# Where the expert rows stand between the heads and the routing of one block

## The chip, the cores and the metric

The kernel runs on one core of a Trainium2 chip. The metric is the device time of one execution in microseconds: the median of three runs before the change is 5131.2 us (5123.02 to 5132.25).

## The reference, cut to what matters

One inference step of a two-layer trunk over one block of 128 context tokens and four blocks of 128 latent tokens. Each layer projects the tokens, runs four kinds of head groups, merges them and then runs a product-key expert layer (PEER). What stands around the change is this:

```
def merge_groups(outs, g, w_out):                 # end of the mixer
    o = rms_norm(concat(outs) in 4 groups of 256, g)
    return o @ w_out                              # 1024 x 1024
x  = layer_norm(alpha * x + g1 * merge_groups(...), ln1_g, ln1_b)
h  = x * (1 + sc2) + sh2                          # input of the experts
q  = (h @ peer_w_q).reshape(128, 8, 2, 128)       # routing
s  = q . peer_sub_keys                            # 16 score rows of 128
top 16 of each, top 16 of their 256 sums -> eid (128 x 8 x 16), gate
act = gelu(sum_d peer_u[eid] * h)                 # "u" rows
out = sum_k gate * act * peer_v[eid]              # "v" rows
x  = layer_norm(alpha * x + g2 * out, ln2_g, ln2_b)
```

Each token picks 8 x 16 experts; each expert is one row of `peer_u` and one of `peer_v`, 1024 floats.

## The kernel before, in words

**Steps.** The program is a sequence of steps, each a block of instruction streams for the five engines with a barrier behind it. `step_attend_route(L, b, ..., E)` runs the heads of token block b of layer L, its output projection, its first layer norm and its routing. In the same step the experts of an earlier block, `E`, are worked off beside it. There are ten such steps: one without experts, two in which E holds 4 expert heads, one with 5, and six with all 8. The last six are the long ones, some 437 us each.

**Rows.** An expert row is one gather: 128 experts of 1024 floats (512 KB), one per token, by an indirect DMA that GpSimd issues (L502) into a ring of 16 slots, 8 in `ring` and 8 in `W`. A "u" row is multiplied with the tokens' input and summed by VectorE (L603, one instruction). A "v" row is weighted and added up: every second one by VectorE (L613), the others by TensorE with a diagonal matrix that ScalarE makes (L545, L571, 4 matmul instructions). In 8 rows of an 8-head step there are thus 6 rows of VectorE and 2 of TensorE. GpSimd may gather row r only when row r-16 has been used (L494 to L501).

**Who stands where.** Each engine has its own program order, and `rows(share)` puts the rows up to `share`/256 of all rows at that place of the order. With 8 heads a share is a row number; with 4 heads it is halved, with 5 heads multiplied by 0.625. On GpSimd `rows(share)` gathers up to 16 rows beyond it. `SHARES` (L66) holds, by the number of heads, the rows per attention head, four places `TAIL[0..3]` counted from the end of the heads `A_END`, and the rows per routing stage. `A_END` is 108 with 8 heads, row 42 with 4 heads and row 37 with 5.

**The stretch of the change**, between the last head and the first sort of the routing. VectorE (L1363 to L1394): rows to `A_END`; four sums of squares (L1372) and the mean (L1375); wait for GpSimd's root (L1297); scaling (L1379, `on_done`); rows to `TAIL[1]`; wait for the projection (L1384); two operations; rows to `TAIL[2]`; statistics of the layer norm and wait for a second root (L1301, released into L409); three operations of the norm and two of the modulation (L1391, `x2_done`); rows to `TAIL[3]` and to `ROUTE[3]`, then wait for the scores (L1399). `ROUTE[0..3]` are 156, 164, 172, 180 with 8 heads.

TensorE (L1181 to L1228): transposes of the heads' output (L1184), rows to `TAIL[0]`, first half of the projection (L1190), rows to `TAIL[1]`, second half, rows to `TAIL[3]`, wait for `x2_done`, transposes of the expert input (L1198), the four pieces of the query projection (L1210) with two TensorE rows in each piece, then the scores (L1224). ScalarE copies the transposes to `hT` (L1262, L1267), the queries and the scores (L1272, L1277). SyncE waits for `x2_done` at L1133 and then issues the store of `x2` and the weight pieces `w_q`, 2 MB each, two of them at once and each further one when a piece has been used (L1135 to L1139).

GpSimd (L1295 to L1303): gathers to `A_END` + 16, first root, gathers to `TAIL[2]` + 16, second root, then the rest.

Of the kernel before, what the change touches and what calls it, by code (L numbers as in the profile page):

```python
# [63 lines left out]


SHARES = {  # L66
# [3 lines left out]
}  # L70

# [56 lines left out]
def build(nc, a):  # L128
    es = ExitStack()
    with es:  # L130
# [177 lines left out]
        var_done = sem("var_done")  # L308
        rstd_done = sem("rstd_done")
# [26 lines left out]
        xnew_done = sem("xnew_done")  # L336
# [62 lines left out]
        def of_block(ap, b):  # L399
            return ap[ds(b, 1), :, :].rearrange("b p n -> (b p) n")  # L400

        def layer_norm(link, dve, x, g, b_, out, stats, agg, var, rs, var_sem, pow_sem, pow_n):

            for i in range(2):
                link(dve.bn_stats(stats[:, i, :], x[:, i * 512:(i + 1) * 512]))
            link(dve.bn_aggr(agg[:, :], stats[:, :, :].rearrange("p a n -> p (a n)")))
            dve.tensor_scalar_add(var, agg[:, 1:2], EPS).then_inc(var_sem, 1)
            dve.wait_ge(pow_sem, pow_n)
            link(dve.tensor_scalar(x, x, agg[:, 0:1], rs, ALU.subtract, ALU.mult))  # L409
            link(dve.tensor_tensor(x, x, g, ALU.mult))  # L410
            return dve.tensor_tensor(out, x, b_, ALU.add)  # L411
# [643 lines left out]
        def step_attend_route(L, b, context, weights, E):  # L1055
# [6 lines left out]
            HEAD_SHARE, tail, q_share, route_share = SHARES[E.heads if E is not None else PH]  # L1062
# [41 lines left out]
            with nc.Block() as block:  # L1104
# [43 lines left out]
                def _(pe):  # L1148
# [39 lines left out]
                    for c in range(2):  # L1188
                        for k in range(KD):
                            last = pe.matmul(bank(2 + c), hT[:, k, :], w_out[:, k, c * 512:(c + 1) * 512], start=(k == 0), stop=(k == KD - 1))  # L1190
                        if c == 0:
                            rows(TAIL[1])
                    last.then_inc(y_done, 1)
                    rows(TAIL[3])

                    pe.wait_ge(x2_done, 1)
                    for k in range(KD):
                        last = pe.transpose(ps[:, k * P:(k + 1) * P], ob[:, k * P:(k + 1) * P], ident[:, :])  # L1198
                    last.then_inc(x2T_done, 1)
                    pe.wait_ge(x2T_sb, 1)  # L1200

                    for i in range(Q_PIECES):
# [27 lines left out]
                @block.scalar  # L1230
                def _(act):
                    rows = experts_scalar(act, E)
                    experts_x2_to_psum(act, E)
                    for i in range(NH):
                        g, h = divmod(i, H)
                        plain = nk == 1 or g == 1
                        src = far(i, 0) if plain else sS[:, i % 2, :]
                        into = pr[:, i % 2, (nk - 1) * P:nk * P] if plain else pr[:, i % 2, 0:nk * P]
                        sc = (MLA_SCALE if g == 1 else SCALE) if plain else 1.0
                        rows(i * HEAD_SHARE)  # L1240
                        act.wait_ge(negmax, i + 1)

                        if i >= 2:
                            act.wait_ge(prT_done, i - 1)
                        if g == 2:
                            act.activation(small[:, 32 + h:33 + h], sinks[:, h:h + 1], ACT.Exp, bias=small[:, 16 + i:17 + i]).then_inc(sink_done, 1)
                        if plain and nk > 1:
                            act.activation(pr[:, i % 2, 0:lat], near(i, lat), ACT.Exp, bias=small[:, 16 + i:17 + i], scale=sc,
                                           accum_out=small[:, 32 + h:33 + h])
                        act.activation(into, src, ACT.Exp, bias=small[:, 16 + i:17 + i], scale=sc,  # L1250
                                       accum_out=small[:, 36 + i:37 + i]).then_inc(exp_done, 1)
                        act.wait_ge(prT_done, i + 1)

                        if i >= 2:
                            act.wait_ge(pv_done, i - 1)
                        if nk > 1:
                            act.copy(prT[:, i % 2, 0:lat], near(i, lat))
                        act.copy(prT[:, i % 2, (nk - 1) * P:nk * P], far(i, 1)).then_inc(prT_sb, 1)
                        rows(i * HEAD_SHARE + HEAD_MID)
                    rows(A_END)  # L1260
                    act.wait_ge(oT_done, 1)
                    act.copy(hflat, ps[:, 0:KD * P]).then_inc(oT_sb, 1)  # L1262
                    rows(TAIL[3])

                    act.wait_ge(x2_done, 1)
                    act.wait_ge(x2T_done, 1)
                    act.copy(hflat, ps[:, 0:KD * P]).then_inc(x2T_sb, 1)  # L1267
                    for i in range(Q_PIECES):
                        c = i
                        rows(before(i))  # L1270
                        act.wait_ge(q_done, i + 1)
                        act.copy(qsel[:, 4 * c:4 * c + 4, :], bank(2 + i % 2).rearrange("p (g t) -> p g t", t=P)).then_inc(q_sb, 1)  # L1272
                        rows(ROUTE[i])
                    for i in range(Q_PIECES):
                        c = i
                        act.wait_ge(sc_done, i + 1)
                        act.copy(scores[:, 4 * c:4 * c + 4, :], bank(i % 2).rearrange("p (g n) -> p g n", n=PK)).then_inc(sc_sb, 1)  # L1277
                    for i in range(4, 12):
                        rows(ROUTE[i])
                        if i == 10:  # L1280
                            act.wait_ge(cent_done, 1)
                            act.activation(fe, fe, ACT.Exp).then_inc(expf_done, 1)
                    rows(256)

                @block.gpsimd
                def _(pool):
# [3 lines left out]
                    for i in range(NH):  # L1290
# [1 line left out]
                            rows(HEAD_MID)  # L1292
                            experts_gpsimd_ended(pool, E)
                        rows(i * HEAD_SHARE)
                    rows(A_END)  # L1295
                    pool.wait_ge(var_done, 1)
                    pool.tensor_tensor(rstd[:, :], ve[:, :], neg_half[:, :], ALU.pow).then_inc(rstd_done, 1)  # L1297
                    rows(TAIL[0])
                    rows(TAIL[2])
                    pool.wait_ge(var_done, 2)  # L1300
                    pool.tensor_tensor(rstd[:, 0:1], ve[:, 0:1], neg_half[:, 0:1], ALU.pow).then_inc(rstd_done, 1)  # L1301
                    for i in range(12):
# [6 lines left out]
                def _(dve):  # L1309
# [63 lines left out]
                                                        op0=ALU.mult, op1=ALU.add, accum_out=small[:, g:g + 1])  # L1373
                    link(last)
                    dve.tensor_scalar(ve[:, :], small[:, 0:4], 1.0 / GW, EPS, ALU.mult, ALU.add).then_inc(var_done, 1)  # L1375
                    dve.wait_ge(rstd_done, 1)
                    for g in range(4):
                        o = ob[:, g * GW:(g + 1) * GW]
                        last = dve.scalar_tensor_tensor(o, o, rstd[:, g:g + 1], og_bc[:, g * GW:(g + 1) * GW], ALU.mult, ALU.mult)  # L1379
                    last.then_inc(on_done, 1)  # L1380
                    rows(TAIL[0])
                    rows(TAIL[1])
                    dve.wait_ge(y_done, 1)
                    link(dve.tensor_tensor(xa, ps[:, 2 * 512:4 * 512], bc[:, 0, :], ALU.mult))  # L1384
                    link(dve.scalar_tensor_tensor(xa, xs[:, :], ALPHA, xa, ALU.mult, ALU.add))
                    rows(TAIL[2])
                    layer_norm(link, dve, xa, bc[:, 1, :], bc[:, 2, :], xs[:, :], st12, mv, ve[:, 0:1], rstd[:, 0:1],
                               var_done, rstd_done, 2).then_inc(xnew_done, 1)
                    dve.wait_ge(xnew_done, 1)
                    link(dve.tensor_tensor(ob, xs[:, :], sc2_bc, ALU.mult))  # L1390
                    dve.tensor_tensor(ob, ob, sh2_bc, ALU.add).then_inc(x2_done, 1)  # L1391
                    rows(TAIL[3])
                    for i in range(4):
                        rows(ROUTE[i])  # L1394

# [231 lines left out]
```

## Time and profile before

| | |
|---|---|
| median of three runs | 5131.2 us |
| the profiled execution | 5136.05 us, its span 5134.2 us |
| VectorE busy | 3429.4 us, 67% of the span |
| TensorE busy | 2998.4 us, 58% |
| GpSimd busy | 2831.8 us, 55% |
| ScalarE busy | 633.6 us, 12% |
| moved by DMA | 1690 MB, mean 329 GB/s, 1353 MB of it by the gathers |

How to read it: no engine is busy for more than two thirds of the span, so the shares alone name no bound. A row of a timeline is start, duration, engine, line, operation, tiles, and in brackets the idle time before it and what ended it. A row of windows gives the busy time of each engine in a stretch, then TensorE's granted clock (1.00 is 2.4 GHz, 0.50 is 1.2 GHz), the busy share of the 16 DMA engines and GB/s. Times are from the start of the span. The step from 1391 to 1828 us is the one looked at throughout: layer 0, block 3, with 8 expert heads beside it.

### The profile page before, as it was taken

Reading aid. Unit: us, or ns where it says so; the run is one execution under the profiler, and the core shown is the slowest. Engines: PE = TensorE matmul, PEld = TensorE weight load, DVE = VectorE, ACT = ScalarE, POOL = GpSimd, SP = SyncE. Lnnn points to the kernel's source line nnn. Section 1 sums busy time; section 2 is a strip of 40 time slices with the busy share of each in tenths; the row PEclk is TensorE's granted clock in tenths of the full one; section 3 lists DMA queues with packets and bytes.
Section 4 is the critical chain, followed back from the end, with each engine's and each line's share of the span. In section 5 each row is a group of like instructions: output and inputs, shape, how many; then the busy total and the mean of one; then the engine's idle time right before and its main releaser. Section 6 shows DMA issues by size and latency. Waiting matters only on the chain. (4 is left out here: it accounts for less than half of the span.)

```text
span 5134.2 us, 34522 instructions
## 1 busy us (share of the span) xinstructions
PE 2998.4 (58%) x9560; PEld 1557.9 (30%) x9560; DVE 3429.4 (67%) x6877; ACT 633.6 (12%) x1577; POOL 2831.8 (55%) x2837
## 2 busy tenths in 40 slices
PE   7646866366366546557564577646554653664454
PEld 1333444234133223311232234423322331341111
DVE  1255667776786867773568556668686777869765
ACT  0101020120021111000111011112111101200000
POOL 1116645376566656644654465436664664765775
PEclk8778868688677768778777787777776886876667
DMA  8447789799899989989897778869998998998998
GB/s 328 164 163 249 259 326 349 278 372 387 306 401 353 365 343 357 390 320 372 318 383 272 288 244 322 308 254 404 351 373 333 360 399 305 404 355 308 378 393 336
DMA packets 439839, 1690.09 MB, mean 329 GB/s; under 512 B 53120, under 2 KB 66496, under 8 KB 427568
## 3 DMA queue, kind: packets, MB, share of 16 engines
q0 software_dynamic: 370528, 1353.39, 68.9%
q1 hardware_dynamic: 69120, 334.49, 16.7%
q8 instruction: 79, 1.29, 0.1%
q14 instruction: 112, 0.92, 0.0%
HBM read 1660.02 MB, written 33.95 MB: 330 GB/s over the span
## 5 line engine op out<-in xcount | busy, mean ns | idle before, releaser
L571 PE MATMUL ps<-ring,diag 128*128 128x512 f32 x1456 | 869.2, 742 | 829.2 <-ACT diag L545 732.0
L502 POOL DMA_INDIRECT ring<-in_peer_u,eid_s x728 | 790.4, 1086 | 528.1 <-DVE dots L603 297.2
L502 POOL DMA_INDIRECT ring<-in_peer_v,eid_s x728 | 743.3, 1021 | 429.1 <-PE ps L571 189.5
L502 POOL DMA_INDIRECT W<-in_peer_v,eid_s x552 | 570.9, 1034 | 330.5 <-issue 124.1
L571 PE MATMUL ps<-W,diag 128*128 128x512 f32 x1104 | 614.8, 695 | 228.3 <-DMA W<-in_peer_v,eid_s 156.2
L603 DVE CUSTOM_DVE_ANT_0 ring<-ring,ps 128x1024 f32<-128x1024 f32 x552 | 659.8, 1216 | 127.1 <-DMA ring<-in_peer_u,eid_s 124.6
L603 DVE CUSTOM_DVE_ANT_0 W<-W,ps 128x1024 f32<-128x1024 f32 x552 | 657.8, 1216 | 113.1 <-DMA W<-in_peer_u,eid_s 111.5
L571 PEld LDWEIGHTS ps<-ring,diag 128*128 128x128 f32 x1456 | 321.0, 235 | 1290.1 <-issue 1115.3
L502 POOL DMA_INDIRECT W<-in_peer_u,eid_s x552 | 547.8, 992 | 263.4 <-issue 126.2
L613 DVE SCALAR_TENSOR_TENSOR acc<-ring,wsel,acc 128x1024 f32<-128x1024 f32 x364 | 474.4, 1303 | 109.8 <-DMA ring<-in_peer_v,eid_s 77.2
L613 DVE SCALAR_TENSOR_TENSOR acc<-W,wsel,acc 128x1024 f32<-128x1024 f32 x276 | 355.5, 1288 | 51.0 <-DMA W<-in_peer_v,eid_s 26.1
L571 PEld LDWEIGHTS ps<-W,diag 128*128 128x128 f32 x1104 | 219.9, 212 | 536.1 <-issue 289.5
L869 PE MATMUL ps<-W,hT 128*128 128x512 f32 (+1 forms) x800 | 322.7, 565 | 30.5 <-DVE hT L999 22.0
L1210 PEld LDWEIGHTS ps<-hT,W 128*128 128x128 f32 x2560 | 298.1, 193 | 49.5 <-issue 33.6
L1210 PE MATMUL ps<-hT,W 128*128 128x128 f32 x2560 | 300.7, 277 | 19.1 <-ACT hT L1267 10.4
L545 ACT ACTIVATE diag<-ident,wsel 128x128 f32<-128x128 f32 x640 | 229.0, 398 | 670.8 <-PE ps L571 436.6
L603 DVE CUSTOM_DVE_ANT_0 ring<-ring,x2e 128x1024 f32<-128x1024 f32 x176 | 219.1, 1282 | 90.5 <-DMA ring<-in_peer_u,eid_s 89.7
L493 POOL COPY eid_s<-eid_e 128x16 uint32<-128x16 uint32 x80 | 21.4, 267 | 415.4 <-DMA eid_e<-expert_ids 335.4
L1158 PE MATMUL ps<-ktB,xs 64*128 64x512 f32 x64 | 49.3, 1130 | 321.2 <-DMA xs<-spill_state 198.9
L869 PEld LDWEIGHTS ps<-W,hT 128*128 128x128 f32 x800 | 150.8, 202 | 191.4 <-issue 166.1
L750 PE MATMUL ps<-W,condS 128*2 128x512 f32 x384 | 174.4, 615 | 48.4 <-DMA toep<-in_b_ada 48.3
L1173 PE MATMUL ps<-ident,big 128*128 128x128 f32 x504 | 104.1, 345 | 103.8 <-ACT big L1250 103.7
(212 smaller groups left out, 3194.3 us busy)
## 6 DMA issues: line engine op xcount, KB each, us to landing
W<-in_w_q SPq DMA_DIRECT2D x40, 2048.0 KB
W<-in_w_ada SPq DMA_DIRECT2D x24, 2048.0 KB
W<-in_w_out SPq DMA_DIRECT2D x10, 4096.0 KB, 30.8
W<-in_w_in SPq DMA_DIRECT2D x16, 2048.0 KB, 11.3
ring<-in_peer_u,eid_s POOLq DMA_INDIRECT x728, 8.6
ring<-in_peer_v,eid_s POOLq DMA_INDIRECT x728, 6.6
toep<-mod_rows SPq DMA_DIRECT2D x20, 512.0 KB, 8.9
aux<-mod_rows SPq DMA_DIRECT2D x19, 512.0 KB, 10.3
```

The source lines that it names most:

```text
L493: pool.tensor_copy(eid_s[:, h % 4, :], eid_e[:, ds((E.first + h) * TOPK, TOPK)]).then_inc(ids_staged, 1)
L502: pool.indirect_dma_start(slot(E, r), None, a["peer_u"] if kind == "u" else a["peer_v"], bass.IndirectOffsetOnAxis(ap=eid_s[:, h % 4, k:k ...
L545: act.activation(diag[:, n % DIAGS, :], ident[:, :], ACT.Copy, scale=wsel[:, h % 2, k:k + 1]).then_inc(diag_done, 1)
L571: last = pe.matmul(acc_ps[:, c * 512:(c + 1) * 512], diag[:, (E.by_pe[r] - 1) % DIAGS, :], slot(E, r)[:, c * 512:(c + 1) * 512], start=Fal ...
L603: dve.tensor_tensor_reduce(out=slot(E, r), in0=slot(E, r), in1=x2, scale=1.0, scalar=0.0, op0=ALU.mult, op1=ALU.add, accum_out=dots[:, h % ...
L613: dve.scalar_tensor_tensor(acc[:, :], slot(E, r), wsel[:, h % 2, k:k + 1], acc[:, :], ALU.mult, ALU.add).then_inc(used_dve, 1)
L750: last = pe.matmul(bank(c % NB, parts=2), condS[:, k, :], ada[:, c % NB, k, :], start=(k == 0), stop=(k == KD - 1))
L869: last = pe.matmul(bank(c, n), hT[:, k, :], w_in[c][:, k, :], start=(k == 0), stop=(k == KD - 1))
L1158: pe.matmul(near(i, lat), q, k[:, k0 * P:k0 * P + lat], start=True, stop=True)
L1173: last = pe.transpose(into, pr[:, i % 2, s * P:(s + 1) * P], ident[:, :])
L1210: last = pe.matmul(bank(2 + i % 2)[:, g * P:(g + 1) * P], w_q[c][:, k, g * P:(g + 1) * P], hT[:, k, :], start=(k == 0), stop=(k == KD - 1))
```

## The change

Four edits, all in the order of the work; no operation is added or left out.

1. The places between heads and routing move: with 8 heads `TAIL` goes from rows 116, 124, 132, 148 to 116, 136, 142, 148; with 4 heads from rows 50, 58, 62, 68 to 49, 60, 64, 68. With 5 heads they stay at 47, 57, 60, 65.
2. VectorE does the rows to `TAIL[0]` before its wait for the first root and no longer behind the scaling, and the rows to `TAIL[3]` inside the layer norm, between the statistics and the wait for the second root, and no longer behind `x2_done`.
3. GpSimd runs its first root when it has gathered to `A_END - HEAD_SHARE` + 16 (row 115 with 8 heads, for 124 before), and the second at `TAIL[1]` + 16 (row 152, for 148 before).
4. TensorE does rows to the middle of `TAIL[0]` and `TAIL[1]` between the halves of the projection, rows to `TAIL[2]` behind it, and those to `TAIL[3]` behind the transposes of the expert input. ScalarE makes the diagonals of the rows to `TAIL[0]` before it copies the transposes of the heads' output.

```
 SHARES = {
-    8: (9, (8, 16, 24, 40), 8, 9),
-    4: (7, (16, 32, 40, 52), 14, 8),
+    8: (9, (8, 28, 34, 40), 8, 9),
+    4: (7, (14, 36, 44, 52), 14, 8),
     5: (5, (16, 32, 36, 44), 20, 8),
...
-        def layer_norm(link, dve, x, g, b_, out, stats, agg, var, rs, var_sem, pow_sem, pow_n):
+        def layer_norm(link, dve, x, g, b_, out, stats, agg, var, rs, var_sem, pow_sem, pow_n, meanwhile=None):
...
             dve.tensor_scalar_add(var, agg[:, 1:2], EPS).then_inc(var_sem, 1)
+            if meanwhile is not None:
+                meanwhile()
             dve.wait_ge(pow_sem, pow_n)
...                                                              # TensorE
                         if c == 0:
-                            rows(TAIL[1])
+                            rows((TAIL[0] + TAIL[1]) // 2)
                     last.then_inc(y_done, 1)
-                    rows(TAIL[3])
+                    rows(TAIL[2])
 
                     pe.wait_ge(x2_done, 1)
                     for k in range(KD):
                         last = pe.transpose(ps[:, k * P:(k + 1) * P], ob[:, k * P:(k + 1) * P], ident[:, :])
                     last.then_inc(x2T_done, 1)
+                    rows(TAIL[3])
                     pe.wait_ge(x2T_sb, 1)
...                                                              # ScalarE
-                    rows(A_END)
+                    rows(TAIL[0])
                     act.wait_ge(oT_done, 1)
...                                                              # GpSimd
-                    rows(A_END)
+                    rows(A_END - HEAD_SHARE)
                     pool.wait_ge(var_done, 1)
                     pool.tensor_tensor(rstd[:, :], ve[:, :], neg_half[:, :], ALU.pow).then_inc(rstd_done, 1)
                     rows(TAIL[0])
-                    rows(TAIL[2])
+                    rows(TAIL[1])
                     pool.wait_ge(var_done, 2)
...                                                              # VectorE
                     dve.tensor_scalar(ve[:, :], small[:, 0:4], 1.0 / GW, EPS, ALU.mult, ALU.add).then_inc(var_done, 1)
+                    rows(TAIL[0])
                     dve.wait_ge(rstd_done, 1)
...
                     last.then_inc(on_done, 1)
-                    rows(TAIL[0])
                     rows(TAIL[1])
...
-                               var_done, rstd_done, 2).then_inc(xnew_done, 1)
+                               var_done, rstd_done, 2, lambda: rows(TAIL[3])).then_inc(xnew_done, 1)
...
                     dve.tensor_tensor(ob, ob, sh2_bc, ALU.add).then_inc(x2_done, 1)
-                    rows(TAIL[3])
```

## Rows read from the trace of the kernel before

**Rows 1.** Windows of the 8-head step: stretch of the change, query projection, first sorts.
```profile
1561.00:1631.00 70.00, 36.03 (x76) 15.76 (x76) 42.52 (x60) 5.80 (x12) 39.54 (x41) 0.70 0.85 308
1631.00:1693.00 62.00, 52.67 (x332) 41.60 (x332) 35.11 (x50) 8.56 (x20) 42.57 (x44) 0.93 1.02 411
1693.00:1741.00 48.00, 18.96 (x28) 6.09 (x28) 46.83 (x169) 2.93 (x9) 28.75 (x28) 0.66 1.02 400
```

**Rows 2.** Waits of VectorE over the span: us in total, times, longest.
```profile
DVE aux L1384 <- PE ps L1190: 117.1, 10, 18.9
DVE big L1399 <- ACT W L1277: 94.3, 10, 47.0
DVE aux L1379 <- POOL rstd L1297: 71.7, 10, 10.4
DVE aux L409 <- POOL rstd L1301: 26.8, 10, 3.9
```

**Rows 3.** Timeline around the first root; last, the page's line of the v gathers' landing.
```profile
1558.98 1.43 POOL L502 DMA_INDIRECT ring<-in_peer_v,eid_s  x1 [0.30 <-issue]
1561.02 0.17 DVE L1375 TENSOR_SCALAR ve<-small 128x4 f32<-128x4 f32 x1
1570.51 1.05 POOL L1297 TENSOR_TENSOR rstd<-ve,neg_half 128x4 f32<-128x4 f32 x1
1571.59 1.67 DVE L1379 SCALAR_TENSOR_TENSOR aux<-aux,rstd,W 128x256 f32<-128x256 f32 x4 [10.41 <-POOL rstd L1297]
...
ring<-in_peer_v,eid_s POOLq DMA_INDIRECT x728, 6.6
```

**Rows 4.** Timeline of TensorE between the transposes and the projection.
```profile
1576.78 3.75 PE L571 MATMUL ps<-W,diag 128*128 128x512 f32 x4 [1.49 <-ACT diag L545]
1582.87 7.03 PE L1190 MATMUL ps<-W,hT 128*128 128x512 f32 x16
```

**Rows 5.** Timeline of VectorE from the projection's result to the modulation.
```profile
1600.23 1.23 DVE L1384 TENSOR_TENSOR aux<-ps,aux 128x1024 f32<-128x1024 f32 x1 [11.74 <-PE ps L1190]
1615.88 0.81 DVE L409 TENSOR_SCALAR aux<-aux,mv,rstd 128x1024 f32<-128x1024 f32 x1 [3.94 <-POOL rstd L1301]
1620.51 1.23 DVE L1391 TENSOR_TENSOR aux<-aux,toep 128x1024 f32<-128x1024 f32 x1
```

**Rows 6.** Timelines of TensorE (expert input to scores) and VectorE (sort, gates).
```profile
1641.23 3.84 PE L1210 MATMUL ps<-hT,W 128*128 128x128 f32 x32 [1.16 <-ACT hT L1267]
1688.87 3.84 PE L1224 MATMUL ps<-aux 128*128 128x128 f32 x32
1693.37 1.84 DVE L1399 MAX8 big<-W 128x8 f32<-128x128 f32 x9 [4.25 <-ACT W L1277]
1805.08 0.29 DVE L1446 TENSOR_TENSOR gates<-big,small 128x128 f32<-128x128 f32 x1
```

**Rows 7.** Timelines of the step without experts: end of the modulation, first query matmul.
```profile
238.58 1.23 DVE L1391 TENSOR_TENSOR aux<-aux,toep 128x1024 f32<-128x1024 f32 x1
248.77 1.62 PE L1210 MATMUL ps<-hT,W 128*128 128x128 f32 x6 [6.94 <-DMA W<-in_w_q]
```

**Rows 8.** The weights' DMA queue from 1654 to 1660 us, beside gathers: packets, MB, share.
```profile
q1 hardware_dynamic: 125, 1.95, 76.8%
```

**Rows 9.** Timelines of a 4-head, the 5-head and the sixth 8-head step: the same events.
```profile
804.15 1.22 DVE L1391 TENSOR_TENSOR aux<-aux,toep 128x1024 f32<-128x1024 f32 x1
817.51 2.72 PE L1210 MATMUL ps<-hT,W 128*128 128x128 f32 x22 [1.16 <-ACT hT L1267]
2640.71 1.23 DVE L1391 TENSOR_TENSOR aux<-aux,toep 128x1024 f32<-128x1024 f32 x1
2655.09 3.84 PE L1210 MATMUL ps<-hT,W 128*128 128x128 f32 x32 [1.16 <-ACT hT L1267]
4059.51 0.17 DVE L1375 TENSOR_SCALAR ve<-small 128x4 f32<-128x4 f32 x1
4136.95 1.27 PE L1210 MATMUL ps<-hT,W 128*128 128x128 f32 x9 [1.16 <-ACT hT L1267]
```

More of the change, by code:

```diff
@@ L400, in of_block, with layer_norm @@
             return ap[ds(b, 1), :, :].rearrange("b p n -> (b p) n")
-        def layer_norm(link, dve, x, g, b_, out, stats, agg, var, rs, var_sem, pow_sem, pow_n):
+        def layer_norm(link, dve, x, g, b_, out, stats, agg, var, rs, var_sem, pow_sem, pow_n, meanwhile=None):
             for i in range(2):
@@ L407, in layer_norm @@
             dve.tensor_scalar_add(var, agg[:, 1:2], EPS).then_inc(var_sem, 1)
+            if meanwhile is not None:
+                meanwhile()
             dve.wait_ge(pow_sem, pow_n)
@@ L1191, in _ @@
                         if c == 0:
-                            rows(TAIL[1])
+                            rows((TAIL[0] + TAIL[1]) // 2)
                     last.then_inc(y_done, 1)
-                    rows(TAIL[3])
+                    rows(TAIL[2])
                     pe.wait_ge(x2_done, 1)
@@ L1199, in _ @@
                     last.then_inc(x2T_done, 1)
+                    rows(TAIL[3])
                     pe.wait_ge(x2T_sb, 1)
@@ L1259, in _ @@
                         rows(i * HEAD_SHARE + HEAD_MID)
-                    rows(A_END)
+                    rows(TAIL[0])
                     act.wait_ge(oT_done, 1)
@@ L1294, in _ @@
                         rows(i * HEAD_SHARE)
-                    rows(A_END)
+                    rows(A_END - HEAD_SHARE)
                     pool.wait_ge(var_done, 1)
@@ L1298, in _ @@
                     rows(TAIL[0])
-                    rows(TAIL[2])
+                    rows(TAIL[1])
                     pool.wait_ge(var_done, 2)
@@ L1375, in _ @@
                     dve.tensor_scalar(ve[:, :], small[:, 0:4], 1.0 / GW, EPS, ALU.mult, ALU.add).then_inc(var_done, 1)
+                    rows(TAIL[0])
                     dve.wait_ge(rstd_done, 1)
@@ L1380, in _ @@
                     last.then_inc(on_done, 1)
-                    rows(TAIL[0])
                     rows(TAIL[1])
@@ L1387, in _ @@
                     layer_norm(link, dve, xa, bc[:, 1, :], bc[:, 2, :], xs[:, :], st12, mv, ve[:, 0:1], rstd[:, 0:1],
-                               var_done, rstd_done, 2).then_inc(xnew_done, 1)
+                               var_done, rstd_done, 2, lambda: rows(TAIL[3])).then_inc(xnew_done, 1)
                     dve.wait_ge(xnew_done, 1)
@@ L1391, in _ @@
                     dve.tensor_tensor(ob, ob, sh2_bc, ALU.add).then_inc(x2_done, 1)
-                    rows(TAIL[3])
                     for i in range(4):
```

4 rows, old and new, of the table SHARES are left out of this document.

## The prediction

> **What bounds the kernel now.** I read the page first: no engine is busy for more than 67% of the span, so the bound has to be read stage by stage. The windows of one 8-head step show it [rows 1]. In the query projection and in the first sorts the DMA engines are full (1.02, 400 to 411 GB/s), so there an expert row (0.524 MB) can arrive at best every 1.28 us. Only the stretch of the change has room: 0.85 and 308 GB/s over 70 us. VectorE is the bound behind the scores (46.83 of 48 us) and TensorE, with little idle time, in the query projection. Then the waits of VectorE [rows 2]: four of them stand in the stretch, 117.1, 71.7 and 26.8 us for the projection and the two roots, and 94.3 us behind it for the scores. Without the step that has no experts (47.0 of the last, 18.9 of the first) some 240 us remain over nine steps. They are not all to be had. What releases the sorts is a chain: scaling, projection, layer norm, `x2_done`, weights, queries, scores. So the question is how much earlier the chain ends. A wait of VectorE that is filled with rows gains nothing by itself.
>
> **The 8-head step, part by part.** T is 1561.02 us, when the mean of squares starts [rows 3]. Before, the scaling starts at T+10.6 and ends at T+12.2.
>
> First root. Between 1558.98 and its root at 1570.51 GpSimd issues nine gathers, rows 115 to 123 [rows 3], so the gather at 1558.98 is the first one that now stands behind the root. GpSimd is done with row 114 at T-2.3, 0.3 us before that gather, waits for the mean and takes its root from T+0.2 to T+1.3. The root costs nothing on VectorE's path, as 6 instructions for rows 108 to 115 stand before its wait. From the scaling's end at 1573.26 to the wait for the projection, which begins at 1600.23 - 11.74 = 1588.49, VectorE did 12 such instructions for 16 rows [rows 3, 5], 1.27 us each, so these take 7.6 us. Gathers resume at T+1.3, 3.6 us later than now. Row 115 lands 6.6 us after its issue by the median [rows 3], at T+7.9, and is wanted at T+6.6. So the scaling ends between T+9.5 and T+10.8; I take T+10.0, 2.2 us earlier than now, with eight more rows done.
>
> Projection. TensorE's transposes take 2.0 us (1573.26 to 1575.29, where its idle time before 1576.78 begins) and its two rows 109 and 113 6.1 us (1576.78 to 1582.87), at the lower clock at first [rows 3, 4]. The 1.5 us wait for a diagonal between them goes, since ScalarE makes those during the first wait. The projection starts at T+18.1. Up to 1600.23 now pass 17.4 us for two halves (7.0 us each at most) and two rows, so some 1.7 us a row [rows 4, 5]. With three rows (117, 121, 125) it is 18.9 us: T+37.0 against T+39.2 now. By then VectorE has 15 instructions behind it, 19.1 us from T+10; by supply, row 135 lands at 1.3 + 20 x 1.28 + 6.6 = T+33.5. Either is before T+37.0, so a wait of 2 to 8 us stays where 11.7 us was.
>
> Layer norm. From T+37.0: two operations 2.5 us, 4 instructions for rows 136 to 141 5.1 us, statistics 1.9 us, then 5 instructions for rows 142 to 147 6.4 us: T+52.9. GpSimd's gather of row 151 is out at 1.3 + 37 x 1.28 = T+48.7, and its second root of 0.6 us is over by T+49.5, so the wait of 3.9 us goes. Norm and modulation take 5.9 us (1615.88 to 1621.74) [rows 5]: `x2_done` at T+58.8, against T+60.7. This is the small part of the gain, 1.9 us.
>
> Query projection. Now it starts 19.5 us behind `x2_done` (1641.23) [rows 5, 6], as TensorE has rows up to 148 ahead of its transposes, and those are gathered, weighted and multiplied only when VectorE, behind `x2_done`, gets to them. This cover goes, and what is late next is the first `w_q` piece, issued only at `x2_done`. The step without experts shows its price with nothing beside it: 9.0 us (239.81 to 248.77, ended by the DMA) [rows 7]. Store and piece are 2.6 MB, 6.4 us at 410 GB/s, so 2.6 us pass before they flow. With gathers beside it a piece had 76.8% of the engines' time [rows 8]: 8.4 us for 2.6 MB, 11.0 us in all. Between 9.0 and 11.0 I take 10.5, since gathers are queued by then. Transposes, one cold TensorE row (145, 3.8 us) and ScalarE's copy need under 8 us and are hidden. The first query matmul is at T+69.3 against T+80.2: 10.9 us earlier. From there to the scores TensorE is packed, 47.6 us (1641.23 to 1688.87) [rows 6], and this I leave as it is.
>
> Supply. Do the rows keep up? Row 179 lands at 1.3 + 64 x 1.28 + 6.6 = T+89.8 plus 9.6 MB for four weight pieces, two stores and the keys, 23.4 us: T+113.2. The sorts now start at T+132.4 [rows 6] and would at T+121.5, so supply has 8 us of slack. The wait for the scores grows from 4.3 to about 8 us, at no cost. Behind the sorts' start VectorE is full [rows 1], 112.0 us to the gates at 1805.37 [rows 6], so what is gained there stays to the step's end.
>
> A rule of the Trainium skill speaks against the 77%. "DMA: Bandwidth & Descriptors", in "Queues, rings and completion order", has each DMA engine take turns between its queues, a packet at a time. Taken as equal shares the weights would get half of the engines, against the 76.8% of [rows 8], and the sum would be 19 to 27 us (rival b) in place of 59.
>
> **The other steps.** Of the six 8-head steps five have the same 10.4 us wait; the one whose mean is at 4059.51 has its first query matmul at 4136.95, T+77.4 [rows 9], so it gains 8.1. In the 4-head steps 4 instructions (5.1 us) take the place of a 2.9 us wait, a diagonal wait of 1.5 us goes, and 2 instructions (2.6 us) take the place of a 0.7 us wait: `x2_done` is 2.6 us later. The first query matmul was 12.1 us behind it (805.37 to 817.51) [rows 9] and would be 9.0 to 11.0 behind: between 0.5 earlier and 1.5 later, I take +0.5. In the 5-head step 5 instructions (7.0 us) take the place of 3.5 us and 4 (4.6 us) of 1.1 us, less 1.5: `x2_done` 5.5 us later, its distance 13.1 (2641.94 to 2655.09) [rows 9] down to 9.0 to 11.0: +1.4 to +3.4, I take +2.5. The step without experts doesn't change.
>
> **The sum.** 5 x 10.9 + 8.1 - 2 x 0.5 - 2.5 = 59 us, from a profiled 5136.05 to 5077. The median of the runs shown is 4.9 us below the profiled one; taken off 5131.2 it gives 5072.
>
> **Rivals.** (a) More than this. If the weights need 9.0 us, and row 115 lands in time, an 8-head step gains 12.9 us, the sixth 10.1, and the other three lose 0.4 in sum: 74 us, 5057. Supply sets the floor: T+113.2 for row 179 and some 5 us for the last row's work and the scores (T+118), 14 us per step, 5049. For it speaks that VectorE's rows now wait, so GpSimd may have few gathers queued at `x2_done`; against it, that gathers run without a break up to there.
>
> (b) Weights share equally with gathers. 2.6 MB at half of 410 GB/s take 12.8 us, 15.4 with the start, which moves the first query matmul to T+74.2, and pieces three and four (2.1 MB, 12.8 us) each miss TensorE's pace of 11.9 us (a quarter of the 47.6) [rows 6] by 0.9. Each 8-head step gains 4.2, all six 25, less 6 for the three others with their 4 us later weights: 19 to 27 us, 5104 to 5112. [Rows 8] speak against it. By the Trainium skill's rule named above (DMA: Bandwidth & Descriptors) this would be the case.
>
> (c) The stall only moves. 16 rows more stand before `x2_done` and VectorE has 24 instructions left instead of 36 before the scores; were the chain as long as before, the wait for the scores would take what the others gave. This holds if the first query matmul stays at T+80, which needs another hold than the TensorE rows: 5131.
>
> (d) Slower. TensorE's row 145 now stands behind `x2_done` and the transposes, at T+65, and GpSimd's gather of row 161, due at 1.3 + 46 x 1.28 = T+60, waits for it: 5 us, on top of 3.6 at the root. Supply of row 179 then comes at T+122. Should the weights, which take the engines from T+61 to T+76, not fill that hole, or TensorE's rows inside the four pieces wait for their gathers one by one, the scores come later than T+132. That needs 15 us beyond T+113 and decides from there; at 2 us per 8-head step with the 3.5 us of the others it is 5147. Against it: in this hole the DMA engines are busy with 5.2 MB of weights anyway.
>
> **Chances.** Forecast (5072, itself 5060 to 5090) 0.60; (a) 0.12; (b) 0.16; (c) 0.06; (d) 0.06. The range takes in (a) and most of (b): 5046 to 5108. A measurement of this kernel can tell about 0.2%, 10 us, from no change. (a), (b) and the forecast are all faster by more: 0.88; same 0.06, slower 0.06.
>
> **What would show it.** In an 8-head step of the new profile: the wait at the scaling is gone or under 1.5 us; the wait at L1384's operation 2 to 8 us; none for the second root; `x2_done` at T+57 to T+61; the transposes of the expert input directly behind it; the first query matmul released by the DMA of `w_q`, not by ScalarE, at T+67 to T+71; from it to the scores 47 to 49 us; the wait for the scores 6 to 10 us; the window from T to T+70 at a DMA share above 0.95. The forecast is wrong if the first query matmul is not before T+75, if TensorE idles over 3 us for gathers inside the four pieces, or if the stretch from the first sort to the gates takes more than 114 us.

## The result: a quarter of the forecast gain

The changed kernel takes 5119.7 us (median of 20 runs, 5111.4 to 5135.6) against 5133.3 us for the kernel before, run beside it (20 runs, 5123.0 to 5145.9). The ratio is 0.9974, with a 95% interval of 0.9967 to 0.9982: 13.7 us faster, where 59 were forecast. The direction was right; the time lies outside the range of 5046 to 5108. The profiled execution has a span of 5118.2 us, 16.0 less than before.

Line numbers move by two or three: L1383 is the scaling, L1387 the projection's result, L1394 the modulation (`x2_done`), L1200 the transposes of the expert input, L1213 the query projection, L1227 the scores, L1401 the first sort, L573 the TensorE rows. First the timeline of the kernel after for the step that the prediction followed, where T is 1562.04; the parts that answer to [rows 3 to 6] (start, duration, engine, line, operation, tiles, idle time before it and what ended it):

```profile
1562.04 0.17 DVE L1378 TENSOR_SCALAR ve<-small 128x4 f32<-128x4 f32 x1
1562.29 1.05 POOL L1300 TENSOR_TENSOR rstd<-ve,neg_half 128x4 f32<-128x4 f32 x1 [2.60 <-DVE ve L1378]
1569.67 1.67 DVE L1383 SCALAR_TENSOR_TENSOR aux<-aux,rstd,W 128x256 f32<-128x256 f32 x4
...
1589.72 7.03 PE L1192 MATMUL ps<-W,hT 128*128 128x512 f32 x16
1597.63 1.22 DVE L1387 TENSOR_TENSOR aux<-ps,aux 128x1024 f32<-128x1024 f32 x1
1614.10 0.87 DVE L411 TENSOR_SCALAR aux<-aux,mv,rstd 128x1024 f32<-128x1024 f32 x1 [0.46 <-POOL rstd L1304]
1618.78 1.23 DVE L1394 TENSOR_TENSOR aux<-aux,toep 128x1024 f32<-128x1024 f32 x1
1620.06 1.97 PE L1200 MATMUL ps<-ident,aux 128*128 128x128 f32 x8 [12.91 <-DVE aux L1394]
1621.82 2.56 PE L573 MATMUL ps<-ring,diag 128*128 128x512 f32 x4
1634.26 6.66 PE L1213 MATMUL ps<-hT,W 128*128 128x128 f32 x32 [9.88 <-DMA W<-in_w_q]
1642.47 3.73 PE L1213 MATMUL ps<-hT,W 128*128 128x128 f32 x32
1684.71 3.84 PE L1227 MATMUL ps<-aux 128*128 128x128 f32 x32
1689.21 3.00 DVE L1401 MAX8 big<-W 128x8 f32<-128x128 f32 x15 [8.01 <-ACT W L1280]
1800.90 0.29 DVE L1448 TENSOR_TENSOR gates<-big,small 128x128 f32<-128x128 f32 x1
```

Read it from the top. The root's wait of 10.4 us is gone and the scaling ends at T+9.3. The projection is done at 1596.75 and VectorE takes it up 0.9 us later, so the 11.7 us wait is gone too. `x2_done` is at 1620.01, T+58.0, and the transposes follow at once. Then TensorE has one row and stands idle for 9.88 us, which the DMA of `w_q` ends. The first 32 query matmuls take 6.66 us where the same ones took 3.84 before [rows 6] and where the next ones take 3.73. The sorts start at T+127.2, 5.2 us earlier than before; the prediction had 10.9. The gates come at T+239.2.

The waits of VectorE over the whole span, after (us, times, longest), answer to [rows 2]:

```profile
DVE ring L605 <- DMA ring<-in_peer_u,eid_s: 279.9, 134, 11.0
DVE W L605 <- DMA W<-in_peer_u,eid_s: 173.6, 90, 10.7
DVE big L1401 <- ACT W L1280: 119.1, 10, 47.1
DVE aux L1387 <- PE ps L1192: 48.3, 4, 18.9
DVE aux L411 <- POOL rstd L1304: 1.6, 3, 0.7
DVE aux L1383 <- POOL rstd L1300: 1.2, 1, 1.2
```

The two waits for roots fell from 98.5 to 2.8 us and the one for the projection from 117.1 to 48.3: 164.5 us in all. The wait for the scores rose from 94.3 to 119.1, and the waits for the u rows' gathers from 325.9 (214.4 in `ring`, 111.5 in `W`) to 453.5. These two take 152.4 us back. VectorE's busy time is 3429.4 us in both kernels, so its waits can shrink only as far as the span does.

The windows of the same step, after, answer to [rows 1]: the stretch of the change, the query projection, and then two parts around its start.

```profile
1562.00:1632.00 70.00, 37.26 (x88) 17.47 (x88) 54.91 (x79) 7.44 (x15) 53.48 (x53) 0.74 0.96 363
1632.00:1689.00 57.00, 50.03 (x320) 41.54 (x320) 22.88 (x32) 6.78 (x16) 30.69 (x32) 0.93 1.02 413
1624.50:1634.00 9.50, 0.00 (x0) 0.00 (x0) 2.83 (x5) 0.00 (x0) 4.75 (x6) 0.61 1.03 433
1634.20:1640.80 6.60, 6.54 (x33) 6.58 (x34) 1.23 (x2) 0.00 (x0) 0.00 (x0) 0.54 0.98 411
```

The stretch now uses 0.96 of the DMA engines instead of 0.85. In the idle 9.5 us TensorE's granted clock goes down, to the lower of its two levels (0.50, 1.2 GHz), and it is there for nearly all of the first half piece (0.54).

The same events in all ten steps, us from the mean of squares, worked out from the two timelines. "Weights" is `x2_done` to the first query matmul, "queries" from there to the first sort:

| step | x2_done | weights | queries | first sort | gates |
|---|---|---|---|---|---|
| 8 heads, before (five; the sixth in brackets) | 60.7 | 19.5 | 52.2 | 132.4 (129.7) | 244.4 (242.0) |
| 8 heads, after, mean of six | 59.2 | 14.4 | 54.5 | 128.1 | 240.1 |
| 4 heads, before | 45.2, 45.8 | 12.1, 12.4 | 46.1, 46.4 | 103.4, 104.6 | 175.7, 177.3 |
| 4 heads, after | 46.6, 46.5 | 11.3, 11.4 | 48.6, 47.7 | 106.5, 105.6 | 178.8, 178.0 |
| 5 heads, before | 47.6 | 13.2 | 71.2 | 132.0 | 215.4 |
| 5 heads, after | 51.9 | 13.0 | 73.8 | 138.7 | 222.2 |

The six 8-head steps gain 4.7, 5.2, 4.2, 3.8, 1.7 and 3.6 us, 23 in sum; the 4-head steps lose 3.1 and 0.7 and the 5-head step 6.8. That is 12.6 of the 16.0 us between the spans.

### The profile page after: what moved, and what is told of

Its sections match the earlier page's. It is cut to its first block and busy times, and to the rows that moved or that the text cites. A ratio compares the mean times of both kernels' runs of the same rounds, so it can differ in the third digit from the quotient of the medians.

```text
span 5118.2 us, 34523 instructions
## 1 busy us (share of the span) xinstructions
PE 2992.2 (58%) x9560; PEld 1573.7 (31%) x9560; DVE 3429.4 (67%) x6877; ACT 633.8 (12%) x1577; POOL 2827.5 (55%) x2837
## 5 line engine op out<-in xcount | busy, mean ns | idle before, releaser
L573 PE MATMUL ps<-ring,diag 128*128 128x512 f32 x1456 | 874.8, 746 | 676.6 <-ACT diag L547 590.4
L573 PE MATMUL ps<-W,diag 128*128 128x512 f32 x1104 | 580.3, 663 | 193.5 <-DMA W<-in_peer_v,eid_s 133.2
L573 PEld LDWEIGHTS ps<-ring,diag 128*128 128x128 f32 x1456 | 323.3, 237 | 1121.0 <-issue 918.3
L1213 PE MATMUL ps<-hT,W 128*128 128x128 f32 x2560 | 320.6, 288 | 81.6 <-DMA W<-in_w_q 81.6
L573 PEld LDWEIGHTS ps<-W,diag 128*128 128x128 f32 x1104 | 211.6, 204 | 486.9 <-issue 273.7
L1213 PEld LDWEIGHTS ps<-hT,W 128*128 128x128 f32 x2560 | 318.2, 204 | 118.9 <-issue 115.7
```

Source lines behind the costliest of these rows:

```text
L573: last = pe.matmul(acc_ps[:, c * 512:(c + 1) * 512], diag[:, (E.by_pe[r] - 1) % DIAGS, :], slot(E, r)[:, c * 512:(c + 1) * 512], start=Fal ...
L1213: last = pe.matmul(bank(2 + i % 2)[:, g * P:(g + 1) * P], w_q[c][:, k, g * P:(g + 1) * P], hT[:, k, :], start=(k == 0), stop=(k == KD - 1))
```

## The experiments

Three questions: what makes the weights late, what makes the first query matmuls slow, and which part of the change brings the gain. Each kernel is the changed one with one edit, unless it says otherwise. Ratios are against the kernel before.

**Keeping TensorE busy ahead of the weights.** e1 puts unread matmuls ahead of the query projection:

```
+                    for _ in range(8):
+                        pe.matmul(bank(2), ident[:, :], ob[:, 0:512], start=True, stop=True)
```

> The changed kernel plus 8 matmuls of 512 columns (their sum is read by no one) on TensorE between its last tail row and the query projection, so that it isn't idle while the first weights load. Theory A (the gain was lost to the weights' late landing, 14 us behind x2_done, and to TensorE's lower clock in the first half piece, 6.66 us for 3.84): the half piece is back at 3.7 to 3.9 us, each of nine steps is 2.5 to 2.8 us shorter, 22 to 25 us in all, about 5096. Rival B (supply of the expert rows now sets the start of the sorts): the half piece is faster but TensorE then waits for gathers inside the pieces, 0 to 5 us in all.

Measured: 5111.3 us, 0.9949 [0.9931, 0.9967], where theory A had 5096. It doesn't answer its question in the step looked at: eight were too few. TensorE's timeline of e1, its two rows of matmuls and two windows behind them:

```profile
1625.09 7.03 PE L1204 MATMUL ps<-aux,ident 128*128 128x512 f32 x16
1635.06 5.24 PE L1215 MATMUL ps<-hT,W 128*128 128x128 f32 x23 [2.94 <-DMA W<-in_w_q]
```
```profile
1629.00:1632.00 3.00, 3.00 (x8) 1.09 (x6) 1.28 (x1) 0.00 (x0) 2.21 (x3) 1.00 1.03 437
1635.00:1638.00 3.00, 2.94 (x14) 2.97 (x15) 1.23 (x2) 0.00 (x0) 0.00 (x0) 0.50 1.01 431
```

The clock was granted in full while the unread matmuls ran, then TensorE was idle for 2.94 us, and the query matmuls behind it ran at 0.50. In the 5-head step, from the first query matmul to the sorts, e1 took 70.3 us instead of 73.8. So e9 uses twelve, in the 8-head steps alone (the edit is that of e1 with `range(12 if E is not None and E.heads == PH else 0)`).

> The changed kernel plus 12 matmuls of 512 columns that no one reads, in the 8-head steps alone, so that TensorE is busy until the first weights land (with 8 it was idle 2.9 us and the granted clock was back at 0.50 before the first query matmul). Theory A2 (the late weights cost some 3 to 4 us of each 8-head step and the clock another 2.8 us): first half piece 3.7 to 4 us in place of 6.66, 2.0 to 2.8 us in each of six steps, 12 to 17 us under the change, 5103 to 5108. Rival: the clock's loss is hidden, as TensorE's rows inside the pieces wait for gathers: 0 to 5 us.

Measured: 5113.4 us, 0.9958 [0.9946, 0.9970]. TensorE's timeline of e9, where T is 1551.2:

```profile
1611.54 2.75 PE L573 MATMUL ps<-ring,diag 128*128 128x512 f32 x4
1614.12 10.46 PE L1204 MATMUL ps<-aux,ident 128*128 128x512 f32 x24
1624.42 3.73 PE L1215 MATMUL ps<-hT,W 128*128 128x128 f32 x32
```

Without an idle stretch the first half piece takes 3.73 us, and the time from there to the sorts is 52.0 us in place of 55.0, as in the kernel before (52.1). The clock term is thus shown: 3.0 us in this step, 2.2 us in the mean of the six. About 0.5 us of it goes again, as the first query matmul comes up to 1.3 us behind the first piece's landing, held by the unread matmuls. The kernel is 6 us faster than the changed one (8 by the ratios), half of the 12 to 17 us expected.

**Sending the weights earlier.** e3 leaves them behind `x2_done` but puts the first two pieces ahead of the store of `x2`; e2 sends both at `y_done`, when the projection is done; e5 sends the first at `y_done` and the second at `x2_done`. The edit of e2 in SyncE's order (in e3 the two lines stand behind the wait for `x2_done`; in e5 they are split):

```
+                    sp.wait_ge(y_done, 1)
+                    for c in range(2):
+                        lay(w_q[c].rearrange("p k n -> p (k n)"), a["w_q"][L, c, :, :], piece_in[c])
...                                                  # behind x2_done
-                    for c in range(Q_PIECES):
+                    for c in range(2, Q_PIECES):
```

> The changed kernel with the store of x2 behind the first two w_q pieces in SyncE's order. Theory A: the first piece lands 1.3 to 3 us earlier (0.52 MB less ahead of it, at 80 to 50% of 410 GB/s), 12 to 25 us in all, 5095 to 5108. If the delay is a queue of gathers that was there before the store and not the store: under 5 us. Rival B: no change.

Measured: 5090.5 us, 0.9907 [0.9889, 0.9925], a little better than theory A. In the 8-head steps the first query matmul is 11.1 to 11.9 us behind `x2_done`, and the sorts start near T+125.

> The changed kernel with the first two w_q pieces issued when the projection is done (y_done) and no longer at x2_done. Theory A: the first query matmul comes 6 to 8 us behind x2_done in place of 14, at the higher clock sooner; the 4.2 MB hold back gathers for 10 us while VectorE does rows 136 to 147, which costs x2_done 2 to 5 us; net 4 to 7 us per 8-head step, 5 per other step, 35 to 55 us in all: 5065 to 5085. Rival B: row 179 lands no earlier, the sorts start at T+124 at best, under 15 us in all, or slower than the changed kernel.

Measured: 5072.2 us, 0.9874 [0.9853, 0.9896]. Here two pieces push rows out. VectorE's timeline of e2, where T is 1541.8:

```profile
1588.60 1.22 DVE L605 CUSTOM_DVE_ANT_0 W<-W,ps 128x1024 f32<-128x1024 f32 x1 [4.86 <-DMA W<-in_peer_u,eid_s]
1595.31 1.22 DVE L605 CUSTOM_DVE_ANT_0 W<-W,ps 128x1024 f32<-128x1024 f32 x1 [3.72 <-DMA W<-in_peer_u,eid_s]
1607.70 1.23 DVE L1397 TENSOR_TENSOR aux<-aux,toep 128x1024 f32<-128x1024 f32 x1
```

The modulation ends at T+67.1, nine us later than in the kernel after (2 to 5 were expected), because VectorE waits inside the layer norm for rows that 4 MB of weights have passed. Even so the sorts start at T+124.3.

> The changed kernel with the first w_q piece issued at y_done and the second at x2_done, ahead of the store. Theory A (weights were the chain; with both pieces early they take the gathers' place and push x2_done from T+59 to T+67): one piece holds gathers back 5 us and not 10, x2_done at T+62 to T+64, first query matmul 5 us behind it at T+67 to T+69, sorts at T+119 to T+121: 20 to 30 us under e2, 5042 to 5055. Rival B (supply of rows): sorts stay at T+124 as in e2, 5070, as the same bytes have to arrive before row 179 either way.

Measured: 5047.9 us, 0.9834 [0.9815, 0.9853]. One piece early costs `x2_done` about half as much (T+62.5 to 64.4 in the 8-head steps). TensorE's timeline of e5, where T is 1544.1:

```profile
1608.60 1.97 PE L1205 MATMUL ps<-ident,aux 128*128 128x128 f32 x8 [11.14 <-DVE aux L1399]
1610.37 3.17 PE L573 MATMUL ps<-ring,diag 128*128 128x512 f32 x4
1613.38 3.73 PE L1218 MATMUL ps<-hT,W 128*128 128x128 f32 x32
```

Transposes, a row and the query matmuls now stand one behind the other, with no stall and no slow half piece. The sorts start at T+119.7 to T+121.9, which is what the prediction had promised for the change as it stood (T+121.5). In the 4- and 5-head steps they start at T+100.3 and T+127.9, earlier than before the change.

Is this the early weights alone? e6 makes e2's edit in the kernel before.

> The kernel before with the first two w_q pieces issued at y_done, nothing else. If the change's part was to take away the hold of the TensorE rows (transposes at T+77), early weights alone bring little: the first query matmul was released by ScalarE's copy and not by the DMA; the gathers held back in the tail may cost some: 5125 to 5145. If the weights alone explain what e2 gained, it is 5085 to 5095.

Measured: 5129.2 us, 0.9990 [0.9980, 1.0001]. The first query matmul stays at T+80.2 and the sorts at T+132.4 (only the step without experts starts its sorts earlier, by some 6 us): in the old order TensorE's rows hold the queries, whatever the weights do. Early weights alone can't be told from no change; the same edit in the changed kernel is worth 47 us (e2).

**What the weights wait for.** The change has GpSimd's gathers run closer to `x2_done`. How long the store of `x2` takes from its issue tells how much stands ahead of it, and it is issued just ahead of the weights. DMA issues around `x2_done` (count, KB each, us from issue to landing), kernel before:

```profile
x_state<-aux SPq DMA_DIRECT2D x1, 512.0 KB, 2.9
ring<-in_peer_u,eid_s POOLq DMA_INDIRECT x1, 11.3
```

The same, kernel after:

```profile
x_state<-aux SPq DMA_DIRECT2D x1, 512.0 KB, 7.9
W<-in_peer_u,eid_s POOLq DMA_INDIRECT x2, 18.3
```

The same store needs 5 us more. The queues of the kernel after from 1622 to 1625 us, 2 to 5 us behind `x2_done` (packets, MB, share of the 16 engines):

```profile
q0 software_dynamic: 178, 0.67, 67.4%
q1 hardware_dynamic: 70, 0.26, 21.3%
```

Two thirds of the engines' time belong to the gathers (q0), a fifth to stores and weights (q1). e7 takes the gathers of row 152 and up away from ahead of the weights: GpSimd waits for `x2_done` behind its second root.

```
+                    pool.wait_ge(x2_done, 1)
```

> The changed kernel with GpSimd waiting for x2_done behind its second root, so no gathers of rows 152 and up are queued when the weights are issued. If the queue of gathers delays the store and the first piece (theory A): it lands 9 to 10.5 us behind x2_done in place of 14, as in the kernel before, where the ring was at a standstill; 12 to 24 us less than the change, unless the rows come too late, then 0. If the two queues simply share from the moment both have work: it still lands at 13 to 14 us, and the hold costs up to 5 us in each 8-head step.

Measured: 5111.3 us, 0.9958 [0.9944, 0.9971]. DMA issues around `x2_done`, then TensorE's timeline of e7:

```profile
x_state<-aux SPq DMA_DIRECT2D x1, 512.0 KB, 3.0
```
```profile
1611.86 1.97 PE L1200 MATMUL ps<-ident,aux 128*128 128x128 f32 x8 [11.94 <-DVE aux L1395]
1621.30 5.64 PE L1213 MATMUL ps<-hT,W 128*128 128x128 f32 x32 [5.17 <-DMA W<-in_w_q]
...
1652.74 1.98 PE L573 MATMUL ps<-ring,diag 128*128 128x512 f32 x4 [2.03 <-DMA ring<-in_peer_v,eid_s]
```

The store is back at 3.0 us, the first query matmul 9.5 us behind `x2_done` instead of 14.3, and the first piece has landed 9.1 to 9.4 us behind it instead of 13.9 to 14.7. So the gathers ahead of the weights are what makes them late; that is shown. Most of what is gained is paid back: the held rows are late inside the pieces (2.03 us at 1652.74), and the sorts start between T+123.9 and T+129.1, at T+126.3 in the mean where the changed kernel has T+128.1.

**The TensorE rows.** e8 does rows up to `TAIL[3]` ahead of the wait for `x2_done`; e10 does the same in e5.

```
-                    rows(TAIL[2])
+                    rows(TAIL[3])
```

> The changed kernel with TensorE's rows up to TAIL[3] ahead of its wait for x2_done again. Since VectorE does those rows before x2_done now, TensorE's are done too and the transposes don't come later: no change within 0.2%. If row 145 behind the transposes held up the ring (rival d), the gathers of rows 161 and up come 5 us earlier: 0 to 10 us faster. If the transposes ahead of the rows were what helped: 15 us or more slower.

Measured: 5127.6 us, 0.9985 [0.9973, 0.9998], not faster than the changed kernel but 6 to 8 us slower (by the ratios, by the medians; the two intervals just overlap). The gathers that wait for row 145 are not what costs. In the 8-head steps the sorts start at T+126.2 to T+129.4, much as before the edit; the 4-head steps lose 2.5 to 3.5 us more.

> The kernel of e5 (first piece at y_done, second at x2_done ahead of the store) with TensorE's rows up to TAIL[3] ahead of its wait for x2_done. There the weights no longer release the first query matmul; transposes, row 145 at the lower clock and ScalarE's copy do, 5 us. With the row ahead it is 3.1 us behind x2_done, as in the step without experts: 1.5 to 2 us in each of nine steps, 10 to 18 us under e5, 5030 to 5038. If the clock then stays low in the first half piece, half of that is lost.

Measured: 5046.8 us, 0.9826 [0.9811, 0.9840], where 5030 to 5038 were expected. In the 8-head steps the first query matmul comes at T+65.7 to T+67.0, 2.5 us earlier than in e5 in the step followed (1.2 in the mean), and the sorts at T+119.5 to T+121.6, as in e5. TensorE's timeline of e10 (T is 1541.0), where only the transposes stand between an idle stretch of 6.03 us and the query projection:

```profile
1604.62 1.49 PE L1205 MATMUL ps<-ident,aux 128*128 128x128 f32 x6
1607.27 6.72 PE L1218 MATMUL ps<-hT,W 128*128 128x128 f32 x32 [1.16 <-ACT hT L1275]
```

What is gained is lost in a first half piece of 6.72 us. Nothing in these runs starts the sorts before T+119; whether the supply of rows (the prediction's T+118) or this clock is that floor stays open.

**Which part of the change gains.** e4 keeps the old order in the 4- and 5-head steps (old `SHARES[4]`, and each moved call behind `new = E is not None and E.heads == PH`).

> The changed kernel with the old order and the old places in the steps with 4 and 5 expert heads, the new ones only with 8. By the difference of the two traces from the mean of squares to the gates (+3.1, +0.7 and +6.8 us in the three steps) it should be 10 to 11 us faster than the change, 5109, whatever holds the 8-head steps. If the three steps' losses were chance or given back later: no change.

Measured: 5108.0 us, 0.9943 [0.9923, 0.9963], 12 to 16 us faster than the change as it was made (by the medians, by the ratios), so the losses of those three steps are real. e11 goes further: the kernel before, with its old places and its old order from the projection on, and only the first root's part of the change.

```
-                    rows(A_END)                # ScalarE
+                    rows(TAIL[0])
...
-                    rows(A_END)                # GpSimd, ahead of its first root
+                    rows(A_END - HEAD_SHARE)
...
+                    rows(TAIL[0])              # VectorE, ahead of its wait for the root
                     dve.wait_ge(rstd_done, 1)
```

> The kernel before with the first root alone moved: rows to TAIL[0] ahead of VectorE's wait for it, GpSimd's root eight rows up, ScalarE's rows to TAIL[0] ahead of its copy; old places, everything from the projection on in the old order. The weights stay hidden and TensorE busy ahead of the query projection. By theory A2 each 8-head step gains what the scaling gains, 2.5 to 5 us (scaling 2.9 us and projection 6 us earlier, rows behind x2_done as before), the three others lose 1 to 2: 5105 to 5120, as good as the whole change. If the gain needs the rows ahead of x2_done: 5130.

Measured: 5100.2 us, 0.9932 [0.9920, 0.9945], better than the 5105 to 5120 expected. A part of the change is better than the whole. The timeline of e11, where T is 1551.81:

```profile
1559.44 1.66 DVE L1380 SCALAR_TENSOR_TENSOR aux<-aux,rstd,W 128x256 f32<-128x256 f32 x4
1585.35 1.23 DVE L1385 TENSOR_TENSOR aux<-ps,aux 128x1024 f32<-128x1024 f32 x1 [12.87 <-PE ps L1190]
1605.62 1.23 DVE L1392 TENSOR_TENSOR aux<-aux,toep 128x1024 f32<-128x1024 f32 x1
1625.93 3.84 PE L1210 MATMUL ps<-hT,W 128*128 128x128 f32 x32 [1.16 <-ACT hT L1267]
```

It keeps a wait of 12.87 us for the projection, which the full change had filled, and still has `x2_done` at T+55.0, 3 us earlier than the full change. Its first query matmul comes at T+74.1, where the full change has T+72.2, but it comes with the weights there (ScalarE's copy ends the wait) and at the full clock, so the sorts start at T+127.4 against T+127.2. Over all 8-head steps e11 has them at T+125.8 to T+127.4 and the full change at T+127.2 to T+128.6; the gates of the other three steps come within 2 us of those of the kernel before (0.4 and 1.0 later, 1.9 earlier).

## Why the prediction was wrong

**What held.** The scaling without a wait (T+9.3; T+10.0 was forecast); no wait to speak of at the second root (0.46 us); `x2_done` at T+59.2 in the mean of six (T+58.8); transposes directly behind it; the query projection released by the DMA of `w_q`; a wait of 8.0 us for the scores (about 8); 112 us from the sorts to the gates; a DMA share of 0.96 (above 0.95). The projection ended at T+34.7 (T+37.0) in the step followed, but its wait, given 2 to 8 us, was gone: VectorE itself came 0.9 us after the result, having waited for rows of its own. Up to `x2_done` this miss costs nothing.

**The step that failed first: the weights' 10.5 us.** The prediction put the first query matmul at T+69.3. It comes at T+73.6 in the mean: 4.3 us per step, 26 us over six, and 3.9 of the 4.3 lie between `x2_done` and the query matmul (14.4 us where 10.5 were given). The 10.5 us stood between a piece with no gathers beside it [rows 7] and one taken from [rows 8], where the weights had been flowing for a long time. Neither row shows how a piece starts behind gathers already queued. In the 8-head steps the first piece lands 6.1 to 6.3 us behind the store, before the change as after it, so all of the delay stands ahead of the weights: it is the store's landing, 7.9 us instead of 2.9 in the step followed. e7 (9.5 us behind `x2_done` once the gathers are held) shows what causes it. The row that would have warned stands in [rows 3]: the gathers' landing of 6.6 us is a median over the span, while around `x2_done` they took 11.3 us even before. Once running, the weights kept their share: the second piece landed 6.2 us behind the first, 2.1 MB in 6.2 us or 338 GB/s, 82% of the 413 GB/s of the window, above the 76.8% of [rows 8].

Rival (b) named the right place for the first query matmul (T+74.2) by another mechanism, equal shares, which would make the second piece follow after 10.2 us (2.1 MB at half of 411 GB/s) and not after 6.2; that its number comes near is luck. It read the rule of the Trainium skill ("DMA: Bandwidth & Descriptors", section "Queues, rings and completion order"), that each DMA engine takes turns between its queues a packet at a time, as equal shares. The trace agrees with the rule and not with that reading. The queues of the kernel after from 1629 to 1637 us, then the gathers' queue of the kernel before in the window of [rows 8]:

```profile
q1 hardware_dynamic: 188, 2.82, 82.2%
q0 software_dynamic: 185, 0.67, 20.5%
...
q0 software_dynamic: 131, 0.48, 19.8%
```

The weights have 188 packets and the gathers 185, but 2.82 MB and 0.67 MB: 15.0 KB a packet against 3.6 KB. In [rows 8] it was 125 packets against 131. The turns are equal, and the larger packets take four fifths of the engines, which is why the 76.8% was right for running weights. Between 1622 and 1625 us the packets of both queues are 3.7 to 3.8 KB, so there the store could have had half at most; it had less, 70 packets against 178, and why is not shown.

**The second: "packed, 47.6 us, and this I leave as it is".** From the first query matmul to the sorts the 8-head steps take 54.5 us, not 52.2: 2.3 us, 14 over six. The prediction had itself put an idle TensorE ahead of these matmuls and had priced a slow row (3.8 us at the projection, "at the lower clock at first"), but not a slow half piece. The first half piece takes 6.2 us in the mean of the six, 2.4 more than before, so this is all of it, and e9 gives it back by filling the idle time alone. Both terms together are 40 us, which is what the six steps lack of the 62.6 us forecast (23 measured).

**The third: the 4- and 5-head steps.** They lose 10.6 us where 3.5 were allowed. `x2_done` is 0.7 to 1.4 us later in the 4-head steps (2.6 forecast) and 4.3 in the 5-head step (5.5), so the row arithmetic was on the safe side. What is missing is mostly the slow clock again: from the first query matmul to the sorts the three steps take 1.3 to 2.6 us more, 6.4 in sum, of which the first half pieces are 1.6, 1.6 and 2.3. To this comes a first query matmul 1.6 us later than forecast in the 5-head step, 13.0 us behind `x2_done` where 9 to 11 were given. TensorE's timeline of the kernel after in the first 4-head step and in the 5-head step answers to [rows 9]:

```profile
819.91 5.44 PE L1213 MATMUL ps<-hT,W 128*128 128x128 f32 x32 [4.02 <-DMA W<-in_w_q]
...
2652.54 6.13 PE L1213 MATMUL ps<-hT,W 128*128 128x128 f32 x32 [8.11 <-DMA W<-in_w_q]
```

**The rivals.** (a)'s 12.9 us per 8-head step, and its floor of 14, were reached in no run; e5 and e10 come nearest, with 11 us in the mean (sorts near T+121). (c), that the stall only moves, holds in part: with e11 beside it, everything that the change does behind the first root (new places, rows inside the layer norm, transposes ahead of rows) costs about 20 us instead of gaining. By e4 some 12 of them are the 4- and 5-head steps; in the 8-head steps the TensorE rows that it takes out from ahead of the queries had covered both the weights and the clock. (d)'s hold at row 145 doesn't cost: without it (e8) the kernel is no faster. But a hold like it appears one TensorE row later. GpSimd's timeline of the kernel after:

```profile
1642.91 1.96 POOL L504 DMA_INDIRECT ring<-in_peer_v,eid_s  x1 [12.13 <-PE ps L573]
```

This is the gather of row 165, which waits until TensorE has used row 149, and that stands behind the late first half piece. e8 leaves this hold in place. It costs nothing up to the sorts: the DMA engines still had gathers and weights to move (419 GB/s in these 12 us), and behind the first half piece the query projection is as fast as before.

## What to carry to other kernels

Work that is moved out of the way of a critical step may have been hiding a transfer; before taking it out, issue the transfer earlier (here one 2 MB piece, a stage earlier: 5119.7 to 5047.9 us), and no more of it than the rows behind it can stand (two pieces: 5072.2). Price a transfer from a row in which it starts beside what will be queued ahead of it, not from one where it is running already or alone. And where an edit leaves TensorE idle ahead of a packed stage, that stage's measured duration is no longer its price.

The best kernels of the study are e10 and e5, 1.74% [1.60, 1.89] and 1.66% [1.47, 1.85] faster than the kernel before; they can't be told apart.

## What was unexpected in the hardware

Short idle stretches of TensorE ahead of the query projection were followed by a lower granted clock. In e1 the clock was 1.00 while the unread matmuls ran and 0.50 behind 2.94 us without work. In the kernel after, the first half piece (3.73 to 3.84 us at full clock) took 5.44 us behind 4.02 idle us, 6.13 behind 8.11 and 6.66 behind 9.88. The length of the last idle stretch alone doesn't give the price: e10 has 6.72 us behind 1.16, with an idle stretch of 6.03 us ahead of the transposes.

The DMA engines served a queue of weights and a queue of gathers with equal numbers of packets, 188 and 185 in 8 us, and not with equal shares: the weights' packets were four times as large and took 82.2% of the engines.

A transfer issued by SyncE behind queued gathers starts late and then runs fast. A store of 0.5 MB took 7.9 us with gathers queued and 2.9 to 3.0 with few of them (before, e7), while the pieces behind it followed each other 6.2 us apart in either case. How much of the 5 us is packets already in the engines and how much the engines' choice between the queues, no run here separates.
